# A cap of six gathers in flight on GpSimd's indirect DMA queue

**Profiler page.** How to read it: one execution, slowest core, us unless ns; L and a number is a source line. 1 busy time by engine, 2 the same in 40 slices (tenths; PEclk the granted TensorE clock), 3 DMA queues, 4 the chain that set the end, 5 groups by cost and what they waited for, 6 DMA issues and landing times.

```text
span 4319.9 us, 28222 instructions
## 1 busy us (share of the span) xinstructions
PE 3238.4 (75%) x10114; PEld 1377.6 (32%) x10114; DVE 1988.6 (46%) x4432; ACT 363.7 (8%) x891; POOL 1544.1 (36%) x1608
## 2 busy tenths in 40 slices
PE   7789876857888887758778878768366566696786
PEld 1146544613343232522222223436011111144343
DVE  0102314287766562466667633242756666212132
ACT  0010013102000000100000000130000000002111
POOL 0000000155565564166666641001566666500000
PEclk9999988978899998879989889898688888898898
DMA  7622222588899998599999993124799999832312
GB/s 274 257 105 88 109 102 78 195 302 287 328 412 405 389 396 332 207 369 410 404 411 404 411 363 145 65 98 181 270 372 363 364 377 369 334 146 78 117 67 95
DMA packets 258596, 1131.69 MB, mean 262 GB/s; under 512 B 29548, under 2 KB 34668, under 8 KB 239248
## 3 DMA queue, kind: packets, MB, share of 16 engines
q0 software_dynamic: 221184, 805.40, 48.4%
q1 hardware_dynamic: 33944, 319.25, 19.0%
q10 hardware_dynamic: 3328, 5.24, 0.3%
HBM read 1123.39 MB, written 6.40 MB: 262 GB/s over the span
## 4 chain that ended last, share of the span: by engine, by line
PE 42%; DVE 23%; DMA 14%; POOL 7%; another core or an unknown queue 6%; issue 6%; ACT 2%; SPq 1%; DVEq 0%; ACTq 0%; POOLq 0%
PE ps L225 17%; DVE big L1893 9%; POOL big L1924 7%; DMA big<-in_u,xT 5%; PE ps L1753 5%; PE ps L508 4%; PE ps L1696 4%; DMA big<-in_v,xT 3%; DMA w<-in_w_in 3%; DMA w<-in_w_mod 2%; PE ps L520 1%; PE ps L1197 1%; PE ps L448 1%; PE ps L1233 1%
## 5 line engine op out<-in xcount | busy, mean ns | idle before, releaser
L1753 PE MATMUL ps<-big,bc 128*32 128x512 f32 x3072 | 1053.5, 687 | 366.7 <-DMA big<-in_v,xT 274.2
L1893 DVE CUSTOM_DVE_ANT_0 big<-big,ps 128x1024 f32<-128x1024 f32 x768 | 921.6, 1213 | 263.1 <-DMA big<-in_u,xT 221.9
L1924 POOL DMA_INDIRECT big<-in_u,xT x768 | 732.5, 954 | 652.6 <-issue 200.5
L1924 POOL DMA_INDIRECT big<-in_v,xT x768 | 728.7, 949 | 411.2 <-issue 195.9
L225 PE MATMUL ps<-w,xT 128*128 128x512 f32 x1408 | 617.5, 601 | 31.7 <-DMA w<-in_w_in 25.8
L1753 PEld LDWEIGHTS ps<-big,bc 128*32 128x32 f32 x3072 | 194.3, 118 | 1100.7 <-DMA big<-in_v,xT 571.5
L225 PEld LDWEIGHTS ps<-w,xT 128*128 128x128 f32 x1408 | 270.5, 193 | 373.7 <-issue 364.8
L508 PE MATMUL ps<-w,xT 128*128 128x512 f32 x384 | 180.1, 631 | 53.1 <-DMA w<-in_w_in 52.1
L225 PE MATMUL ps<-w,small 128*2 128x512 f32 x384 | 169.9, 599 | 29.1 <-DMA w<-in_w_mod 28.2
L263 POOL TENSOR_TENSOR small<-small 128x2 f32<-128x2 f32 x11 | 7.7, 701 | 514.4 <-DVE small L277 514.4
L1696 PE MATMUL ps<-tmp,w 128*128 128x256 f32 x768 | 176.9, 393 | 7.1 <-issue 5.1
(11 more groups left out here) (284 smaller groups left out, 3077.8 us busy)
## 6 DMA issues: line engine op xcount, KB each, us to landing
w<-in_w_in SPq DMA_DIRECT2D x58, 2048.0 KB
w<-in_w_mod SPq DMA_DIRECT2D x24, 2048.0 KB
w<-in_w_conv SPq DMA_DIRECT2D x24, 1536.0 KB
w<-in_peer_wq SPq DMA_DIRECT2D x12, 2048.0 KB
w<-in_w_out SPq DMA_DIRECT2D x10, 2048.0 KB
w<-in_conv_out_w SPq DMA_DIRECT2D x6, 2048.0 KB
big<-in_u,xT POOLq DMA_INDIRECT x768
big<-in_v,xT POOLq DMA_INDIRECT x768
```

The lines of the kernel that those rows point to most:

```text
L1753: ins = pe.e.matmul(self.ps[32 * g:32 * g + 32, 2 + half, :], p["diag"][part % 2][:, 256 * g + 32 * m:256 * g + 32 * m + 32], p["ring"][:, ...
L1893: dve.inc(dve.e.tensor_tensor_reduce(out=row, in0=row, in1=p["xc"], scale=1.0, scalar=0.0, op0=ALU.mult, op1=ALU.add, accum_out=p["hid"][t ...
L1924: ins = pool.e.indirect_dma_start(p["ring"][:, slot, :], None, table, bass.IndirectOffsetOnAxis(index, 0))
```

**Old kernel.**

- median of three runs: 4324.13 us (4322.88 to 4325.21)
- profiled execution, its own time: 4321.23 us
- its span: 4319.9 us
- TensorE busy: 3238.4 us (75%)
- VectorE busy: 1988.6 us (46%)
- GpSimd busy: 1544.1 us (36%)
- indirect gathers, count: 768 of `u`, 768 of `v`
- software queue: 805.40 MB, 48.4% of 16 engines' span
- hardware queue of the loads: 319.25 MB, 19.0%

**Reference program.**

```python
def peer_ffn(x, w_q, sub_keys, u_emb, v_emb):      # per chunk of 128 tokens
    q = (xc @ w_q).reshape(128, 8, 2, 128)
    s = jnp.einsum('thid,hikd->thik', q, sub_keys)
    ...                                            # two top-16 lists, then top 16 of their 256 sums
    u = u_emb[eidx]                                # (tokens, 8 heads, 16, 1024)
    hid = jax.nn.gelu(jnp.einsum('td,thkd->thk', xc, u))
    return jnp.einsum('thk,thkd->td', gate * hid, v_emb[eidx])
# called for x and for ctx in layer 0, for x alone in layer 1
```

**Change tried.** Before each gather GpSimd waits, besides the waits that it already has, until the gather six places back in the order has landed. The ring, its slots, the order and all readers stay.

```diff
 RING, LAG = 16, 2
+FLIGHT = 6
 RING_BESIDE = 10
...
                 else:
                     pool.wait_ge(self.pe, name, "sum", b // 2)
+            if at >= FLIGHT:
+                pool.wait_ge(self.gathered[(at - FLIGHT) % ring], name, *order[at - FLIGHT])
             if kind == "u":
```

**Outcome.** The edit cost 0.58% of the run time.

The changed kernel took 4348.89 us (median of 14 runs, 4325.76 to 4371.01) against 4323.52 us for the kernel before (15 runs, 4319.22 to 4338.98): a ratio of 1.0058, 95% interval 1.0041 to 1.0075, so about 25 us slower. The runs also spread more than twice as wide.

What follows compares the result with a forecast made beforehand. The prediction took transfers to bound the three gather stages, with the cap removing no transfer or arithmetic. Its only counted term, +5 us for slower refills on the kernel before's 4323.52 us, gave 4328 us, range 4302 to 4368.

Steps and rivals of the forecast that it cites:

- Transfers set the pace: In the three gather stages the DMA engines, busy 0.96 to 1.02, pass one gather every 1.41 to 1.65 us.
- six in flight at 4.3 us each: In the gather queue, six would allow one gather every 0.72 us, twice the transfers' pace, so engines should not run dry.
- a slower refill of the queue: After GpSimd's stalls for indices, 2 us on each of a few of the 48 routing steps: +5 us.
- The slower rival: Beside weight loads, 12.4 us gathers, six in flight: one per 2.07 us, near 4376 us; slower by over 0.2% had 0.36.
- loads might land sooner: Weight loads on the other queue might land slightly sooner with the cap; counted as nothing.

**Why the time came out on the slow side.**

**The number and the reasoning.** The forecast was 4328 us, within 4302 to 4368, with the likeliest outcome a change of at most 0.2%. The measured 4348.89 us lies inside that range because the range was wide: the reasoning, that a queue of six leaves the transfers' pace alone, did not hold.

**The main cause.** The change costs 0.58%, about 25 us, because it takes away a reserve of queued gathers that the second stage, and less so the first, built up during weight loads. With the cap in the second stage alone the kernel was 0.45% slower (0.28 to 0.62); with the cap in the third stage alone, where no loads run beside the gathers, it was unchanged (0.9991, 0.9973 to 1.0009); and with most of the second stage's weight loads cut to an eighth, in kernels that leave part of layer 1's projections uncomputed, the capped one was no slower than the uncapped one (4333.54 against 4338.69 us). In the kernel before, a seventh or later gather was issued into the queue at 224 of 512 issues in the second stage, at 67 in the first and at 7 in the third.

**How the 18 us of the second stage (780.6 to 798.6 us in the profiles) come about.** A load shares the engines with the gathers, so each gather lands later. Without the cap GpSimd goes on issuing, seven gathers in the first 10 us of a load, and six are then unfinished; over the next 40 us the engines live on them through GpSimd's stalls for indices. With the cap it issues five in these 10 us and waits for landings (58 us in the stage, where there were none; its waits for indices and others shrink by some 40 us, so that it idles 17 us more in all). Afterwards it issues a little faster than before, 3.1 to 3.7 per 5 us against 2.6 to 3.3, but the queue is not rebuilt: ahead of the next load 2.7 gathers are unfinished instead of 4.3, and the engines move 342 GB/s instead of 376. Summed over the stage, by the packets in the trace: the 4 KB packets, one gathered row each, took 164.7 ns in the mean before and 166.7 ns after, which over 65,536 of them on 16 engines is 8 us; and the time in which fewer than 16 packets were under way, counted as whole engines, grew from 30.3 to 39.5 us, 9 us more. Together 17 of the 18 us.

**"Transfers set the pace" was right, but it was taken for a fixed pace.** The prediction took 1.41 us per gather as the engines' own rate and concluded that the queue's length does not matter so long as it isn't empty. The rate changed with the cap: with the wait four places back every stage slowed, the third by 87 us, although nothing else was changed, and its 4 KB packets took 183.8 ns in the mean instead of 170.9. In the uncapped kernel's third stage, packets that start with two to three gathers outstanding take 186 ns in the mean, with three to four 169, with four to five 163; but with the wait four places back the few that start with three to four outstanding take 204 ns, so the number outstanding does not set a packet's time by itself.

**The step that failed: six in flight at 4.3 us each would allow one gather every 0.72 us, so the engines should not run dry.** The 4.3 us is a gather's time with nothing else in the queue. By the same division four in flight would allow one every 1.08 us, well under the 1.41 us; measured with four it was one every 1.67 us in the third stage (854.7 us for 512, stalls included). There the packets show what a place costs: 4.8 us in the mean from the issue to the last packet, and then 1.7 us in the median until the gather four later is issued. The two make 6.5 us, or 1.62 us per gather for four places; outside the three gaps of over 5 us between two issues the mean was 1.61. In the second stage with six places the first part is 6.1 us and the second 2.7, or 1.47 us per gather, and 1.48 was measured. Dividing the time of a lone transfer by the number in flight gives the best case, not the pace: it leaves out the sharing and the hand-over from landing to issue.

**The size.** The prediction put +5 us on a slower refill of the queue after GpSimd's stalls for indices. The sign was right; the whole change measured about 25 us, and the runs place most of it at the weight loads, which that term did not count. How much the index stalls cost by themselves was not measured. The slower rival that the prediction named, that gathers beside weight loads take long by themselves and six in flight then pace them, is close to what happened at the loads: in the first 10 us of a load the capped kernel issued one gather per 1.96 us, where the rival had 2.07. Its time, 4376 us, was too long (its own sum, 100 times 0.5 us on 4324, gives 4374). That loads might land sooner and give time back was counted as nothing, and no stage in which the cap binds became shorter with the loads in place.

**The wait itself** costs at most a small part. Where GpSimd had nothing to wait for, the pause between two issues in the second stage stayed 0.30 us in the median (nine in ten are under 0.31 us before and under 0.36 us after), and with the wait nine places back the kernel took 1.0016 of the time before (1.0001 to 1.0031), part of which may come from the landings that it did wait for, 14 us in the second stage.

**What stays open.** Why a 4 KB packet takes longer in the mean in the stages with a short queue was not shown; the median is the same 159 ns, so the mean grows by the long ones. Why the kernel with the weight loads cut was not faster than the kernel before was not shown either. The first stage's share, some 6 us, rests on the profiles alone. Why the runs of the changed kernel spread over 45 us was not looked into.

**What to carry to other kernels.**

Where a transfer queue shares its engines with bursts of other loads, as here, leave it room to grow during a burst; in this kernel a cap that cut the peaks cost time after the burst. Size such a limit from the deepest state that the trace shows, by counting unfinished transfers at each issue, not from the latency of one transfer: here nine cost 0.16%, six 0.58% and four 7.5%. A DMA share near 1.0 does not say that the rate is fixed; read the bytes per second beside it (in the second stage 389 against 380 GB/s, at shares of 0.98 and 0.97).

**What the runs showed of the hardware.**

Taking away 22 MB of weight loads that ran beside gathers made the kernel 0.28% longer (0.15 to 0.41): in one profile of each, the second stage went from 389 to 355 GB/s and from 780.6 to 791.4 us. Of the 52.7 us of engine time that the loads gave up there, 33.6 us stood empty and the gathers' packets took 26.6 us more (the rest is packets that overlap on one engine). With six in flight and the loads cut, the stage took 772.4 us, so the sign for the stage alone is open. Packets of one size, 4 KB, took 159 ns in the median in every kernel, but 164.6 to 183.8 ns in the mean by stage, the most where only four gathers could be in flight.

From the last packet of a gather to the issue of the one that waited for it, four places on, 1.7 us passed in the median in the third stage, and 1.2 us or more in 95 of 100 cases.
